# Expert weights of a grouped MoE: gate and up loads by halves, and ahead of the down load of the expert before

## The diff under test

The one helper that loaded an expert becomes two. TensorE now also counts `gu_half`, after the matmuls of the first four of the eight row blocks of `hidden`. SyncE asks for the first half of gate and up of an expert when `gu_half` has counted the last list that uses that half of the slot, and for the second half when `gu_mm` has. The order of issue is changed as well: gate and up of expert e + 1 now stand ahead of down of expert e. Waits of the down load, the slots, the splits and the matmuls are as they were.

```diff
--- before.py
+++ after.py
@@ -187,14 +187,18 @@
         experts(nc, b, d)
 
 
-def load_expert(sp, b, d, e, par, after_gu=None, after_dn=None):
-
-    if after_gu:
-        sp.wait_ge(*after_gu)
+def load_gate_up(sp, b, d, e, par, after_gu=None):
+
     for half in range(2):
+        if after_gu:
+            sp.wait_ge(*after_gu[half])
         ks = slice(half * KC // 2, (half + 1) * KC // 2)
         for j, w in enumerate((d["w_gate"], d["w_up"])):
             sp.dma_start(b["w_gu"][:, par, j, ks, :], w[one(e), :, :].rearrange("a (p k) n -> p (a k) n", p=P)[:, ks, :]).then_inc(b["gu_loaded"][par][half], 16)
+
+
+def load_down(sp, b, d, e, par, after_dn=None):
+
     if after_dn:
         sp.wait_ge(*after_dn)
     sp.dma_start(b["w_dn"][:, par, :, :], d["w_down"][one(e), :, :].rearrange("a (p k) n -> p (a k) n", p=P)).then_inc(b["dn_loaded"][par], 16)
@@ -1895,7 +1899,8 @@
                 sp.sem_inc(b["gu_loaded"][1][half], 1)
             sp.sem_inc(b["dn_loaded"][1], 1)
             for e in range(2):
-                load_expert(sp, b, d, e, e)
+                load_gate_up(sp, b, d, e, e)
+                load_down(sp, b, d, e, e)
 
         @block.gpsimd
         def _(pool):
@@ -2076,7 +2081,7 @@
             return [sem(f"{name}{par}") for par in range(2)]
 
         gathered, gates_in, stored = (by_parity(n) for n in ("gathered", "gates_in", "stored"))
-        names = "index_ready waits_alone x_turned xh_ready xl_ready wh_ready wl_ready wdh_ready wdl_ready gu_mm silu_ready u_ready u_turned uh_ready ul_ready dn_mm y_ready end_stored".split()
+        names = "index_ready waits_alone x_turned xh_ready xl_ready wh_ready wl_ready wdh_ready wdl_ready gu_half gu_mm silu_ready u_ready u_turned uh_ready ul_ready dn_mm y_ready end_stored".split()
         s = {n: sem(n) for n in names}
         block = ctx.enter_context(nc.Block())
 
@@ -2116,14 +2121,27 @@
 
         @block.sync
         def _(sp):
-            def load(e, par):
-
-                done = sp.value_load(b["list_info"][0:1, bass.ds(e + (SLOTS - 2), 1)], min_val=0, max_val=LISTS)
-                load_expert(sp, b, d, e, par, (s["gu_mm"], done + 1), (s["dn_mm"], done + 1))
-
-            with sp.Fori(1, NE // 2) as i:
-                load(i * 2, 0)
-                load(i * 2 + 1, 1)
+            def done_before(e):
+                at = slice(e + SLOTS - 2, e + SLOTS - 1) if isinstance(e, int) else bass.ds(e + (SLOTS - 2), 1)
+                return sp.value_load(b["list_info"][0:1, at], min_val=0, max_val=LISTS)
+
+            def gate_up(e, par):
+                done = done_before(e)
+                load_gate_up(sp, b, d, e, par, ((s["gu_half"], done + 1), (s["gu_mm"], done + 1)))
+
+            def down(e, par):
+                done = done_before(e)
+                load_down(sp, b, d, e, par, (s["dn_mm"], done + 1))
+
+            gate_up(2, 0)
+            with sp.Fori(1, NE // 2 - 1) as i:
+                gate_up(i * 2 + 1, 1)
+                down(i * 2, 0)
+                gate_up(i * 2 + 2, 0)
+                down(i * 2 + 1, 1)
+            gate_up(NE - 1, 1)
+            down(NE - 2, 0)
+            down(NE - 1, 1)
             for par in range(2):
                 for half in range(2):
                     sp.wait_ge(gu_loaded[par][half], NE * 16 + par)
@@ -2196,6 +2214,7 @@
 
         @block.tensor
         def _(pe):
+            pe.sem_inc(s["gu_half"], 1)
             pe.sem_inc(s["gu_mm"], 1)
             pe.sem_inc(s["dn_mm"], 1)
 
@@ -2227,6 +2246,8 @@
                         pe.matmul(psum[:, j, :], x_h[:, k, :], wh, start=(k == 0), stop=False)
                         pe.matmul(psum[:, j, :], x_h[:, k, :], wl, start=False, stop=False)
                         last = pe.matmul(psum[:, j, :], x_l[:, k, :], wh, start=False, stop=(k == KC - 1))
+                    if k == KC // 2 - 1:
+                        last.then_inc(s["gu_half"], 1)
                 last.then_inc(s["gu_mm"], 1)
 
             def down(t):
```

## The computation

```python
D_MODEL, N_EXPERTS, TOP_K, D_EXPERT = 1024, 16, 2, 512

def moe(h, w_router, router_bias, w_e_gate, w_e_up, w_e_down):
    ...                                  # gates (rows x 16), two experts per row, zero elsewhere
    y = jnp.zeros_like(hf)
    for e in range(N_EXPERTS):
        u = jax.nn.silu(jnp.dot(hf, w_e_gate[e])) * jnp.dot(hf, w_e_up[e])
        y = y + gates[:, e:e + 1] * jnp.dot(u, w_e_down[e])
    return y.reshape(B, T, D)

# x = x + g2 * moe(rmsnorm(x, ln2) * (1 + sc2) + sh2, ...)
```

## Baseline

| | |
|---|---|
| time, median of 3 runs (lowest, highest) | 1267.9 us (1266.03, 1274.63) |
| time of the profiled execution, its span | 1267.36 us, 1265.6 us |
| TensorE matmul busy | 1136.6 us (90%) |
| VectorE, ScalarE, GpSimd busy | 728.5, 553.0, 352.7 us |
| expert stage in the trace | about 735 to 1255 us |
| gate loads, up loads | 32 each, 1024 KB, 11.3 and 13.4 us to landing |
| down loads | 16, 2048 KB, 11.2 us to landing |
| SyncE's queue waits for `down` matmuls (line 200) | 277.8 us, 14 times |
| SyncE's queue waits for `hidden` matmuls (line 197) | 156.2 us, 9 times |

### Its profile

One profiled execution on the slowest core, in us unless ns is written; L12 is line 12 of the kernel. 1 busy time (PEld: TensorE's weight loads), 2 busy tenths in 40 slices (PEclk: granted clock), 3 DMA queues, 4 the chain that ended last, 5 costly groups with the idle time before them and its releaser, 6 DMA issues. The chain is left out here.

```text
span 1265.6 us, 21695 instructions
## 1 busy us (share of the span) xinstructions
PE 1136.6 (90%) x7066; PEld 937.6 (74%) x7067; DVE 728.5 (58%) x1031; ACT 553.0 (44%) x930; POOL 352.7 (28%) x424
## 2 busy tenths in 40 slices
PE   4899999999778999999997269999999999999983
PEld 1688879988666777777775258888888887778862
DVE  1764410352277777777885756626286586756871
ACT  1764411333254555556552144414265354644760
POOL 1001200122224444444430122333241342333322
PEclk9899999999966999999999579999999999999997
DMA  9827682522197233323311844866679878997774
GB/s 340 307 82 270 226 306 66 186 82 76 50 263 198 79 113 114 103 91 113 113 51 60 338 167 144 293 181 213 213 258 379 271 242 333 321 338 261 254 286 97
DMA packets 87575, 249.31 MB, mean 197 GB/s; under 512 B 16845, under 2 KB 46293, under 8 KB 74194
## 3 DMA queue, kind: packets, MB, share of 16 engines
q1 hardware_dynamic: 75410, 204.36, 44.7%
q0 software_dynamic: 12096, 44.05, 13.2%
HBM read 204.45 MB, written 43.93 MB: 196 GB/s over the span
## 5 line engine op out<-in xcount | busy, mean ns | idle before, releaser
L2227 PE MATMUL psum<-e_w_h,e_x_h 128*128 128x512 f32 x432 | 172.9, 400 | 13.3 <-DVE w_gu L2340 8.2
L2229 PE MATMUL psum<-e_w_h,e_x_l 128*128 128x512 f32 x432 | 170.6, 395 | 0.0
L2228 PE MATMUL psum<-w_gu,e_x_h 128*128 x432 | 170.3, 394 | 0.0
L2174 POOL DMA_INDIRECT out<-e_work,e_to x26 | 84.5, 3249 | 288.9 <-DVE e_work L2328 288.9
L2340 DVE TENSOR_TENSOR w_gu<-w_gu,e_w_h 128x1024 f32 x128 | 147.0, 1219 | 10.3 <-ACT e_w_h L2283 10.3
L2283 ACT ACTIVATE e_w_h<-w_gu 128x1024 fp32r x128 | 123.3, 1048 | 21.1 <-issue 16.4
L524 PE MATMUL psum<-p_w_h,p_h_h 128*128 128x512 f32 (+1 forms) x288 | 106.2, 369 | 3.7 <-DVE p_h_l L683 3.7
L2227 PEld LDWEIGHTS psum<-e_w_h,e_x_h 128*128 128x128 f32 x432 | 82.5, 191 | 31.8 <-DVE w_gu L2340 9.4
L526 PE MATMUL psum<-p_w_h,p_h_l 128*128 128x512 f32 (+1 forms) x288 | 105.3, 366 | 0.0
L525 PE MATMUL psum<-p_w_l,p_h_h 128*128 128x512 f32 (+1 forms) x288 | 105.3, 366 | 0.0
L2229 PEld LDWEIGHTS psum<-e_w_h,e_x_l 128*128 128x128 f32 x432 | 82.1, 190 | 17.3
(11 more groups left out here) (392 smaller groups left out, 2450.5 us busy)
## 6 DMA issues: line engine op xcount, KB each, us to landing
w_gu<-in_w_e_gate SPq DMA_DIRECT2D x32, 1024.0 KB, 11.3
w_gu<-in_w_e_up SPq DMA_DIRECT2D x32, 1024.0 KB, 13.4
w_dn<-in_w_e_down SPq DMA_DIRECT2D x16, 2048.0 KB, 11.2
shared<-in_w_ada SPq DMA_DIRECT2D x24, 1024.0 KB, 6.4
p_w_raw<-in_w_in SPq DMA_DIRECT2D x5, 2048.0 KB, 9.4
tok_d<-p_tok SPq DMA_DIRECT2D x27, 256.0 KB, 2.0
feat_d<-p_work SPq DMA_DIRECT2D x12, 576.0 KB, 3.6
p_work<-in_x SPq DMA_DIRECT2D x9, 512.0 KB, 4.0
```

What stands on the lines that cost most here:

```text
L2227: pe.matmul(psum[:, j, :], x_h[:, k, :], wh, start=(k == 0), stop=False)
L2228: pe.matmul(psum[:, j, :], x_h[:, k, :], wl, start=False, stop=False)
L2229: last = pe.matmul(psum[:, j, :], x_l[:, k, :], wh, start=False, stop=(k == KC - 1))
```

## A guess before measuring

TensorE was taken to bound the kernel over most of the expert stage, so earlier weights gain only where it stopped. Sum: 1267.9 - 14.4 + 1 = 1254.5 us, range 1250 to 1263.

## Timing with the edit

Run time went up by 0.8%.

The change made the kernel slower: 1275.87 us median (14 runs, 1273.18 to 1282.81) against 1265.99 us (14 runs, 1259.65 to 1274.63), a ratio of 1.008 with a 95% interval of 1.0064 to 1.0095. The profiled execution took 1275.37 us, its span is 1273.6 us (before: 1267.36 and 1265.6).

What follows compares the result with a forecast made beforehand.

Steps and rivals of the forecast that it cites:

- Step 1: Expert stage, 1035-1055, 1095-1115, 1215-1235: 69 matmuls missing on TensorE; earlier gate and up loads should win back 14.4 us.
- Step 2: After experts of two or more lists: down load lands 13 to 15 us after hidden matmuls, about 3 us slack; 1 us allowed.
- The prediction's sentence on the other side: Expert changes: down loads over 3 us late, activations 2 us late at ten, 20 us lost against 14: 1274; slower 0.06.
- Step 3: Gate and up loads: first half asked about 5.7 us before the slot is free, rest at 1075.8; both land near 1083.

## Looking back

### Why the prediction was wrong

**The main cause.** The change was slower by 0.8% because each down load came to stand, in SyncE's in-order queue, behind the gate and up loads of the next expert, which wait for the last list of the expert in work. After an expert of two or three lists the down slot is free early: before, those loads went out in a quiet stretch (at 882.47 us for expert 4); after, the same load went out at 916.37, into one of the busiest. The issue before, then after:

```profile
882.47 0.33 SPq L200 DMA_DIRECT2D w_dn<-in_w_e_down  x1
```

```profile
916.37 0.33 SPq L204 DMA_DIRECT2D w_dn<-in_w_e_down  x1
```

The windows of before and after:

```profile
875.00:895.00 20.00, 19.74 (x97) 16.50 (x95) 6.11 (x7) 3.05 (x5) 10.12 (x12) 1.00 0.77 225
...
915.00:935.00 20.00, 20.00 (x96) 16.73 (x95) 19.45 (x19) 15.69 (x19) 7.37 (x3) 1.00 0.56 208
```

```profile
875.00:895.00 20.00, 19.16 (x91) 15.97 (x90) 8.34 (x8) 5.90 (x7) 8.60 (x12) 1.00 0.63 142
...
915.00:935.00 20.00, 20.00 (x97) 16.77 (x96) 15.95 (x15) 13.56 (x17) 4.63 (x5) 1.00 0.99 396
```

The DMA moved 142 GB/s for 225 in the quiet window and 396 for 208 in the busy one (last column). ScalarE's waits for down loads rose from 28.1 us in 6 to 89.2 us in 14. The next list's SiLU (the activation that opens ScalarE's part of a list) stands behind the split of the down weights in ScalarE's program, and at thirteen of the fourteen expert changes it came 1.8 to 3.9 us late, of which some 1.2 us are made up in a step that has no second change. The largest single loss, 4.1 us, is at the one-list expert 4. The down load of the expert after it was asked for behind all of this, and its split started 17.6 us after a SiLU (951.98 - 934.42) that was itself 2.1 us late:

```profile
934.42 0.57 ACT L2333 ACTIVATE e_work<-psum 128x512 f32<-128x512 f32 x1
...
951.98 3.90 ACT L2314 ACTIVATE e_w_dh<-w_dn  x4 [8.01 <-DMA w_dn<-in_w_e_down]
```

With the down load put back ahead after long experts alone, everything else kept, the kernel took 1268.08 us beside 1267.26 of the kernel before: the loss was gone. With the order of before for all experts, and gate and up still asked for by halves, it took 1267.28; with the new order and no halves, 1300.94.

**Step 1: the three stretches in which TensorE stopped before "should go", 14.4 us. Wrong, and the larger miss: none of it came.** The prediction read the chain of waits, saw gate and up land last in two of them, and took the time of their request for the cause. The request did come earlier, and in the changed kernel ScalarE never waits for gate and up (12.2 us before). But the down load is due in the same step, and came last in its place. With the halves kept and the new order at one-list experts alone, where the gain was to be, ScalarE's waits for gate and up were gone, those for down loads were 40.8 us for 28.1, and the kernel took 1268.08 us beside 1267.26: no gain. At a one-list expert 6.29 MB of weights and 1.61 MB of gathers and stores have 17.78 us, 444 GB/s, and the fullest 20 us window found moved 424. The prediction left that product out; all its terms stood in the trace of the kernel before. With the down loads cut to half (385 GB/s) the kernel before, its order untouched, fell from 1266.67 to 1252.55 us, and the changed one took 1254.39: about 14 us were to be had, but from bytes and not from order.

The prediction also took 1101.39, where a piece of the chain ends, for the landing of the last gate and up load. In the trace it landed at 1107.0, 21.4 us after its issue, and ScalarE split the second half from 1107.17.

**Step 2: the down load lands 13 to 15 us after the hidden matmuls, with about 3 us of slack behind a VectorE that is free at 14 to 15; 1 us allowed. Mis-sized, and the limit was taken at the wrong engine.** The down split started 15.8 to 17.9 us after the SiLU at thirteen of the fourteen changes (12.0 at the last, where no gate and up of a next expert stands ahead of the load). VectorE was free at about 14, as forecast, but ScalarE's next SiLU starts 3.8 us after the split does, and so it is late as soon as the split starts later than 14.0 us after the last SiLU. At 13.6 (half loads in the changed kernel) the next SiLU was on time, at 16.0 it was 2.0 us late, and at 18 to 20 (the new order without halves) some 2 us more were lost at each change. An estimate of 13 to 15 against a limit of 14.0 has no margin. In place of the 1 us allowed the change lost 9.9 us net (1265.99 to 1275.87). The prediction's sentence on the other side named just this, a down load over 3 us too late, and gave 0.06 for slower; the fault was to hold it for unlikely. That its 1274 us is close to the 1275.87 measured is in part luck: it set 20 us lost against 14 won, and nothing was won.

**Step 3: the early half.** Asking for the first half early was to help gate and up land sooner. The time from issue to landing of an up load fell from 13.4 us to 10.7, but mostly by the order: it was 11.2 with the new order and no halves, and 14.0 with the halves in the order of before, where they are worth nothing (ratio 1.0005, 0.9987 to 1.0024).

**A name in the waits that misled.** In the changed kernel, TensorE's stops before the gate and up matmuls are put down to VectorE's subtraction of gate and up (line, releaser: us in total, times, longest):

```profile
PE psum L2246 <- DVE w_gu L2361: 12.1, 6, 2.7
```

One would look for late gate and up loads. But no wait of ScalarE for those is left; ScalarE was behind, since it had stood for the down load of the list before. The chain of waits, which goes on from VectorE to ScalarE to the load, has the cause.

What stays open: half loads cut the bytes and the time of one load at once, so the runs don't tell a full DMA from a single long load by themselves; 444 GB/s asked for against 424 seen speaks for the first, as an argument and not as a test. A third slot, or a down load issued from another queue, was not tried.

### What to carry to other kernels

A prefetch that is already early is worth keeping early: before moving a load behind another in an in-order queue, ask what the one in front waits for, and which quiet stretch the moved bytes leave. Before time is promised for an earlier request, divide all the bytes that are due in the tightest step by its length and hold that against the fullest window of the trace; above it, reordering only changes which load is last. Where an engine takes its work in order, look for the latest time at which a wait in its program still costs nothing (14.0 us after the SiLU here), and measure the distance to it in the undisturbed steps. A wait to which the profile gives no releaser can still be one for a load: hold it against the landing times.

### What the runs showed of the hardware that was not expected

In the new order the first half, asked for about 5.5 us earlier, was worth 25 us (1275.87 with it, 1300.94 without, beside 1265.99 and 1267.26 of the kernel before), and in the old order nothing. At a DMA share of 1.01 to 1.03 the DMA moved between 344 and 424 GB/s over 20 us, weights and gathers together, and a down load of 2.1 MB took 13.8 us at the median among other loads, 11.2 us before.
